# Layer 1: the last four groups of gate projections moved behind the gated unit, and ten places instead of eight for normalised tiles

## The edit

The groups of slots 30 and 31 are issued after the 16 tiles of the gated unit and before the pointwise product; their evictions on ScalarE stand before the second and the fourth SiLU. NU goes from 8 to 10, with the two scan buffers R as the further places, so ten subtractions stand on GpSimd before the products of the gated unit, ten normalisations on VectorE within the gated unit, and VectorE's first pointwise gate product comes after normalisation NU + 1, which is the second of those left (the third before). GpSimd issues the load of the first half of the output weights (`wo0`) behind subtraction NU + 3, before behind the last projection group. The waits follow.

```diff
-            NU = 8
-            u1 = [... for i in range(4)] + [t.rearrange("p r k -> p (r k)") for t in tab]
+            NU = 10
+            u1 = [... for i in range(4)] + [t.rearrange("p r k -> p (r k)") for t in tab + R]
...
-                    e.wait_ge(l_mm, mm + 80)
-                    loadl1(e, "wo0", b)
                     def center(n):
...
                     for n in range(NU, 16):
                         center(n)
+                        if n == NU + 3:
+                            e.wait_ge(l_mm, mm + 80)
+                            loadl1(e, "wo0", b)
...
+                    if s == 30:
+                        e.wait_ge(s_sg, 16 * b + 15 + j)
...
-                        e.wait_ge(l_gt, 32 * (b + 1))
+                        e.wait_ge(l_gt, 32 * b + 28)
...
-                        slot_group(b, s, 0)
+                        if s < 30:
+                            slot_group(b, s, 0)
                         if s in cs:
                             convolve(b, cs.index(s))
-                        slot_group(b, s, 1)
+                        if s < 30:
+                            slot_group(b, s, 1)
...
                     for n in range(16):
                         glu(b, n)
+                    for s in (30, 31):
+                        slot_group(b, s, 0)
+                        slot_group(b, s, 1)
                     w1_ready(e, "pw", b)
...
-                        evict(b, s)
+                        if s < 30:
+                            evict(b, s)
...
                     for n in range(16):
                         c, ct = n // 4, n % 4
+                        if n in (1, 3):
+                            evict(b, 30 + n // 2)
                         e.wait_ge(c_u, 16 * b + n + 1)
...
                     for n in range(NU, 16):
                         normalise(n)
-                        if n >= 10:
-                            gate(b, n - 10)
-                    for n in range(6, 16):
+                        if n >= NU + 1:
+                            gate(b, n - NU - 1)
+                    for n in range(15 - NU, 16):
                         gate(b, n)
```

More of the change, by code:

```diff
@@ L1450, in layer1 @@
             c2 = gu[:, 0:8192].rearrange("p (c t) -> p c t", c=4)
-            NU = 8
-            u1 = [gu[:, i * 1024:(i + 1) * 1024].bitcast(F32) for i in range(4)] + [t.rearrange("p r k -> p (r k)") for t in tab]
+            NU = 10
+            u1 = [gu[:, i * 1024:(i + 1) * 1024].bitcast(F32) for i in range(4)] + [t.rearrange("p r k -> p (r k)") for t in tab + R]
             sgf = [gu[:, i * 1024:(i + 1) * 1024].bitcast(F32) for i in (4, 5)]
```

## What the kernel has to compute

```python
def odd_mixer(h, w_in, ..., glu_w, glu_b, dw, ln_g, ln_b, pw, w_out):
    z = h @ w_in
    su, gc, ca, cb, gd = jnp.split(z, [...], axis=-1)      # 512 columns each
    y = s5_ssm(su, ...)
    ya, yb = jnp.split(y @ glu_w + glu_b, 2, axis=-1)
    ssm_out = ya * jax.nn.sigmoid(yb) * jax.nn.silu(gc)
    conv_out = conformer_conv(ca, cb, dw, ln_g, ln_b, pw) * jax.nn.silu(gd)
    return jnp.concatenate([ssm_out, conv_out], axis=-1) @ w_out

def conformer_conv(a, gl, dw, ln_g, ln_b, pw):
    g = a * jax.nn.sigmoid(gl)
    c = causal_depthwise_conv(g, dw)                       # 31 taps
    mu = jnp.mean(c, axis=-1, keepdims=True)
    var = jnp.mean(jnp.square(c - mu), axis=-1, keepdims=True)
    n = (c - mu) * lax.rsqrt(var + EPS) * ln_g + ln_b
    return jax.nn.silu(n) @ pw
```

## Baseline

| what | before |
|---|---|
| median of 3 runs, us (lowest to highest) | 1591.09 (1586.59 to 1591.9) |
| the profiled execution's own time, us | 1595.63 |
| span of its slowest core, us | 1593.7 |
| spans of the 8 cores, us | 1573.1 to 1593.7 |
| TensorE matmul busy, us (share) | 1391.8 (87%) |
| VectorE, ScalarE, GpSimd busy, us | 870.9, 778.8, 614.2 |
| the chain that ended last: TensorE, VectorE, ScalarE, GpSimd | 58%, 15%, 8%, 2% |

### Profiler output for the unedited kernel

How to read it: one execution, slowest core, us unless ns; L and a number is a source line. 1 busy time by engine, 2 the same in 40 slices (tenths; PEclk the granted TensorE clock), 3 DMA queues, 4 the chain that set the end, 5 groups by cost and what they waited for, 6 DMA issues and landing times.

```text
span 1593.7 us, 24466 instructions; the slowest of 8 cores (1573.1 to 1593.7 us)
## 1 busy us (share of the span) xinstructions
PE 1391.8 (87%) x7248; PEld 678.7 (43%) x7248; DVE 870.9 (55%) x1255; ACT 778.8 (49%) x1479; POOL 614.2 (39%) x483
## 2 busy tenths in 40 slices
PE   4799897899899988879897888999877989998697
PEld 2344343444444433434553444654323445553243
DVE  3466584332233647648886945652476927642653
ACT  3535646877443364477774641234455521234443
POOL 0173122544563611410003433552734425553726
PEclk9999998999999999999999999999988999999899
DMA  7832106221685111131117678793139797873137
GB/s 207 147 56 54 28 1 120 95 87 48 203 276 76 27 27 27 22 60 60 60 68 227 209 152 173 190 223 97 27 69 281 258 194 190 196 169 73 27 130 266
DMA packets 141615, 195.20 MB, mean 122 GB/s; under 512 B 29120, under 2 KB 104656, under 8 KB 141264
## 3 DMA queue, kind: packets, MB, share of 16 engines
q1 hardware_dynamic: 94272, 157.29, 33.4%
q0 software_dynamic: 47216, 36.35, 16.6%
HBM read 164.93 MB, written 48.23 MB: 134 GB/s over the span
## 4 chain that ended last, share of the span: by engine, by line
PE 58%; DVE 15%; issue 8%; ACT 8%; DMA 5%; SPq 3%; POOL 2%; DVEq 1%; ACTq 0%; POOLq 0%
PE psd L1044 9%; PE psd L1668 6%; PE psf L1668 6%; PE psf L1044 5%; PE psd L1777 4%; PE psd L1231 4%; DVE hT L619 4%; DVE Y L598 3%; SPq L1524 3%; PE psd L1713 2%; PE psd L1042 2%; PE psd L1763 2%; PE psd L1213 2%; PE psd L1750 2%; DVE hb L764 2%
## 5 line engine op out<-in xcount | busy, mean ns | idle before, releaser
L1044 PE MATMUL psd<-hT,wr 128*128 128x512 bf16 x848 | 198.7, 379 | 2.2 <-ACT Y L1319 2.2
L1213 PE MATMUL psd<-R,Vt 128*128 128x512 bf16 (+1 forms) x320 | 113.9, 356 | 40.9 <-ACT R L1395 38.5
L995 POOL TENSOR_TENSOR gaT<-Y,gaT 128x512 bf16<-128x512 f32 x32 | 38.1, 1190 | 242.8 <-DVE Y L809 242.8
L1395 ACT ACTIVATE R<-psd 128x512 bf16<-128x512 f32 (+3 forms) x214 | 112.2, 537 | 36.6 <-PE psd L1188 20.1
L1668 PE MATMUL psd<-hT,wr 128*128 128x512 bf16 x512 | 123.5, 385 | 3.8 <-ACT Vt L336 1.9
L1044 PEld LDWEIGHTS psd<-hT,wr 128*128 128x128 bf16 x848 | 82.7, 98 | 101.5 <-issue 4.3
L1668 PE MATMUL psf<-hT,wr 128*128 128x512 bf16 x512 | 121.2, 380 | 1.7 <-DVE gbT L1895 1.7
L388 ACT ACTIVATE qkT<-psd 128x1024 bf16<-128x1024 f32 x64 | 65.5, 1023 | 110.1 <-PE psd L1231 57.0
L408 POOL TENSOR_TENSOR Y<-Y 128x1024 f32<-128x1024 f32 x32 | 76.8, 2402 | 108.4 <-DVE Y L402 98.9
L1214 PE MATMUL psd<-R,onesb 128*128 128x512 bf16 (+1 forms) x320 | 114.1, 357 | 0.0
L959 POOL TENSOR_TENSOR qkT<-Y 32x512 bf16<-32x512 f32 x64 | 80.5, 1258 | 78.4 <-DVE Y L514 78.4
(11 more groups left out here) (233 smaller groups left out, 3038.1 us busy)
## 6 DMA issues: line engine op xcount, KB each, us to landing
out<-Y SPq DMA_DIRECT2D x32, 512.0 KB, 4.6
out<-qkT SPq DMA_DIRECT2D x32, 512.0 KB, 4.9
Y<-x SPq DMA_DIRECT2D x26, 512.0 KB, 7.0
wr<-e_w_in POOLq DMA_DIRECT2D x12, 1024.0 KB, 11.9
xb<-x SPq DMA_DIRECT2D x22, 512.0 KB, 3.8
Y<-blob_scratch SPq DMA_DIRECT2D x32, 320.0 KB, 5.8
qkT<-x SPq DMA_DIRECT2D x16, 512.0 KB, 7.2
R<-tab_scratch SPq DMA_DIRECT2D x32, 256.0 KB, 6.0
```

Of the source, the lines that this page charges most:

```text
L1044: ins = e.matmul(psf[4 + n % 3][:], lhsT=w[:, k, m * 128:(m + 1) * 128], rhs=hT[:, k, c * 512:(c + 1) * 512], start=(k == 0), stop=(k == 7))
L1213: e.matmul(psf[2 + hq % 2][:, off:512], lhsT=Vt[:, kt, h * 128:(h + 1) * 128], rhs=PT[n % 3][:, off:512], start=(kt == 0), stop=last)
L1395: e.activation(out=PT[n % 3][:, off:512], in_=(psf[0], psf[1], psf[6])[n % 3][:, off:512], func=AF.Exp, scale=scale).then_inc(a_p, 1)
```

## Forecast, written ahead of the run

The prediction took TensorE in this layer 1 stage to be paced by other engines. Ending the unit 3.4 us earlier and saving 3.1 us behind it made 6.5 us per batch, 13 for two: 1578.5 us, range 1572 to 1587.

## Measured

Run time went down by 0.81%.

| what | before | after |
|---|---|---|
| median, us (runs) | 1593.02 (6; 1586.59 to 1781.84) | 1579.12 (6; 1577.57 to 1581.76) |
| ratio after to before, 95% interval | | 0.9919 [0.9892, 0.9945] |
| the same pair timed again on another occasion (run e4 below) | | 0.9939 [0.992, 0.9958] |
| the profiled execution's own time, us | 1595.63 | 1577.97 |
| span of its slowest core, us | 1593.7 | 1576.1 |

The account below looks back on a forecast made before the run.

Parts of the forecast that it names:

- idle time of TensorE filled by the four groups: Layer 1 stage: four projection groups (6.9 us together) moved from between the statistics to behind the unit, 5.6 us earlier start.
- The price of two more subtractions on GpSimd: Gated unit: two more subtractions ahead of the first gate product give back 2.2 us, so the unit ends about 3.4 us earlier.
- the gate product then stands behind two slow normalisations instead of three: 3.15 us less: Behind the unit: fourth pointwise group starts about 12.3 us after the unit's end instead of 15.4, saving another 3.1 us.
- The sum per sequence: Whole stage: the earlier unit end and the shorter stretch behind it together save 6.5 us per batch, 13 for two.
- The prediction's way to a slower kernel: First output-weight load lands some 8 us after the pointwise product, with a longer unit stall: near 1597 us, chance 0.05.

Follow-up runs that it names:

- e4: The unchanged change timed again beside the kernel before, on the same chip as the other follow-up runs: 1588.36 us median, ratio 0.9939 [0.992, 0.9958].

## Review

### Why the prediction was right, and which step of it was not

**The time.** 1578.5 us was forecast and 1579.12 measured, so the range held it. The size of the gain was forecast at 13 us; the first pair of medians differ by 13.9 us (12.9 us by the ratio), but the stage that was changed lost only 9.4 us, and the same pair timed again differs by 0.61%, about 9.7 us. So some 3 us of the first pair's difference are most likely not the change's: in it the first statistics already began 5.4 us earlier, in code that is the same, and on the second occasion 1.2 us later. That the forecast came within 0.6 us is therefore luck: the gain was overestimated by about 3 us, and the first pair differed by about as much more than the change is worth. On the second occasion the changed kernel took 1588.36 us, beside 1597.31 for the kernel before.

**The main cause: idle time of TensorE filled by the four groups.** The prediction said that TensorE stands behind the unit for SiLUs and gate products, and that projection groups taken from ahead of the unit would start it 5.6 us earlier. Shown: the gated unit started 5.55 and 4.77 us earlier in the two sequences, and in the whole stage, from the first statistics to the end of the pointwise product, TensorE stood 14.2 us per sequence instead of 18.1. With the move alone, eight places and the old order, the stage fell from 84.91 and 83.93 us to 79.87 and 79.22, and the time by 0.74% [0.9908, 0.9944 as the ratio]. With the four groups cut to one matmul in eight, 6.0 us of work less per sequence, the stretch from the unit's end to the end of the pointwise product fell by 1.1 us only. With the move alone that stretch is 1.1 us longer than before (28.5 to 29.6 us), though 6.9 us of groups were put into it. So nearly all of the groups' time is hidden where they now stand. The groups and the first SiLUs, with four evictions between them, took 8.75 us behind the unit, where 8.4 was forecast.

**The price of two more subtractions on GpSimd ahead of the gated unit's first product with silu(gc): 2.2 us forecast.** Right. The unit took 39.8 instead of 37.4 us, both in the change and with the ten places alone; TensorE's wait inside it is 5.67 us with ten subtractions and 3.42 with eight.

**The step that failed: "the gate product then stands behind two slow normalisations instead of three: 3.15 us less".** Behind the unit, VectorE's first pointwise gate product follows the first of the normalisations left, and TensorE stands for it. The profile of the kernel before has 9.45 us for three of them, and the prediction took them as three of 3.15. They were one of 8.25 us and two of 0.68 us. The normalisation that began beside GpSimd's run of subtractions did not end before the run did, and those behind it were quick. In the kernel before, with each subtraction made to wait for the normalisation before it, all eight took 0.69 us, and the fourth pointwise group started 10.9 us behind the unit instead of 15.4. So what counts is when GpSimd's run ends, not how many normalisations stand ahead of the gate product. In the changed kernel the first run was three subtractions long, the two normalisations ahead of the first gate product took 2.68 and 0.68 us, and that product came without holding TensorE; the second one stood behind a normalisation of 3.15 us beside the rest of the subtractions. The change has two subtractions fewer in that stretch, yet the last of them ended 13.1 us behind the unit's end (1161.61 against 1157.29 less 8.74) where it was 12.9 before (1161.20 plus 8.97 against 1162.47 less 5.22): GpSimd waited 1.37 us for the fourth SiLU, which now stands behind four evictions, and took 0.91 us to issue the weight load that was put between; no run took either away alone. TensorE's stop moved from the fourth to the fifth pointwise group and hardly in time: it ended 15.4 us behind the unit before, and 14.4 to 14.6 after. From the unit's end to the end of the pointwise product the change saved 1.8 us (28.5 to 26.8), where 3.1 was forecast.

**So the two places were worth nothing by themselves.** The places alone changed the time by +0.15% (interval -0.04 to +0.33%): 2.4 us more in the unit, 2.8 us less behind it. Added to the move they cost 2.8 to 3.0 us in the unit and save 2.8 to 3.0 us behind it. The sum per sequence, 6.5 us in the forecast, was about 4.7 us: 5.2 earlier, 2.4 given back, 1.8 saved, as means of the two sequences (medians of parts, which do not add up exactly); when the pair was timed again it was 5.6 us.

**The prediction's way to a slower kernel**, that the later load of the first output weights would hold up the output projection, did not come about: there TensorE waited 0.9 us for the last gate product both before and after, and no wait for the load stands in that stretch.

### What to carry to other kernels

Where the busiest engine stands for a chain of short steps on other engines, independent work that now sits ahead of that chain starts the chain earlier if it is moved into the gap; its price there is only what does not fit, here 1.1 us for 6.9 us of work. A further buffer that lets a slow engine run ahead in one place makes whoever queues behind it wait: count both ends before it is called a gain. A mean over a few instructions that share a row is no duration: look at shortest and longest first.

### What the runs showed of the hardware that was not expected

VectorE's normalisation (128x512 float32, both operands in SBUF, 0.68 us) was held up behind the unit for the whole of a gapless run of GpSimd subtractions. On all eight cores it ended 0.55 or 0.56 us after the last of the run: 8.25 us long in a run of eight in the kernel before (8.24 to 8.27), 6.02 in a run of six with ten places alone, 2.68 in a run of three in the changed kernel. Twice the normalisation began while GpSimd still issued the weight load (0.91 us), 0.30 us before the first of two subtractions in the changed kernel and 0.56 us before the first of four with the move alone; it was held through those too, for 3.15 and 5.62 us; what part the issue itself had in that is not shown. Where GpSimd stood idle, one that began 0.29 us before a subtraction took its 0.68 us, and the subtraction took 1.42 us instead of 1.16 (the move alone). VectorE instructions that read one operand from PSUM were not held: in the changed kernel two products of the gated unit took 1.41 us together in the middle of a run of eight subtractions.

It is not always so for two operands in SBUF. At the start of that run VectorE squares a mean (the mean is both operands) and came in after one subtraction; by line in the kernel after, shortest, median and longest in ns, first the square and then the first eight subtractions of the run:

```profile
L1939 DVE TENSOR_TENSOR qkT<-qkT x1: 1182/1182/1182, 1109.7 to 1109.7; 128x512 f32<-128x512 f32 x1
```

```profile
L1639 POOL TENSOR_TENSOR R<-qkT x8: 1158/1162/1618, 1109.2 to 1117.5; 128x512 f32<-128x512 bf16 x8
```

The square took 1.18 us instead of 0.69, and one subtraction 1.62 us instead of 1.16: here GpSimd waited in its turn. What decides who comes next was not tried.

The Trainium skill, "SBUF — State Buffer", section "SBUF: two separate sides", says that VectorE and GpSimd share one pair of ports under an exclusive lock, that a VectorE instruction with two SBUF inputs needs it against a GpSimd one that reads SBUF, and that whoever comes first has it for the whole instruction. The trace agrees on which instructions are held up (0.70 us with a PSUM operand, 8.25 us without). It differs in how long: by that rule the wait would be for one subtraction, as it was for the square; for the normalisation it was the rest of the run, 8.25 us instead of an estimated 1.7 (the 1.0 us left of the subtraction under way and its own 0.68). Nor did coming first help the two that began beside the weight load. Here the measurement decides.
